# Last head by single token tiles and by halves, and units 1 and 2 with VectorE in GpSimd's place

## The chip, the cores and the metric

One Trainium2 chip, a program on all 8 of its cores, which exchange nothing. Each core has TensorE (PE, with its weight loads PEld), VectorE (DVE), ScalarE (ACT), GpSimd (POOL), SyncE (SP, which here issues every load and store), an SBUF of 128 partitions and a PSUM of 8 banks. The metric is the device time in microseconds of the slowest core.

## The reference

A trunk of two layers on x of 1 x 1024 x 1024, fp32. `c` is the conditioning vector; `h` the residual stream.

```python
shift, scale, gate = split(silu(c) @ a_ada_w + a_ada_b, 3)
u = rms_norm(h, g) * (1 + scale) + shift
q, k, v, z = split(u @ a_w_in, 4)                 # 8 heads, 2 sub-heads of 64 each
q, k = rms_norm(q), rms_norm(k)                   # by sub-head
s_j = q_j k_j^T / 8 - slope * dist                # causal, ALiBi slope halves from head to head
a = softmax(s_0) - lam * softmax(s_1)
o = rms_norm(a @ v, subln) * 0.8 * silu(z)        # 128 columns a head
h = h + gate * (o @ a_w_out)
k2, v2 = split((rms_norm(h) * (1 + kv_scale) + kv_shift) @ w_kv, 2)
# layer 1: 16 heads, window of 128, sinks, only queries and gate projected; reads k2, v2
q, z = split((rms_norm(h) * (1 + b_scale) + b_shift) @ b_w_in, 2)
h = h + b_gate * ((attend(rms_norm(q), rms_norm(k2), v2) * silu(z)) @ b_w_out)
```

## The kernel before

Each core returns one tile of 128 tokens. For that it needs layer 0's output for two tiles, its own (t = 0) and the one before it, the halo (t = 1), and the keys and values of all eight. Both tiles' rows are the first two of the core's ordering of tokens.

**Units.** Layer 0 is a loop over units u = 0 to 7, one for each head. Unit u projects queries, gate, keys and values of head u (`project(u, i, chunks)` for the eight token tiles i, eight chunks of 128 channels each), while the attention of head h = u - 1 is woven between the projections on PE. fp32 products are made from two parts: a chunk k of weights is loaded (`load_w`), its high part is written by ScalarE (`split_high(k)`) and its low part, raw less high, by VectorE or GpSimd (`split_low`, line 408), and `three` issues three matmuls (lines 587 to 589). Chunk 8u + c is chunk c of unit u; 64 to 79 are the output projection's. The two semaphores `w_low` (even and odd k) count low parts in order, so a split that changes its engine needs a wait at the seam. A new chunk takes the ring slot of the one eleven before it, and its load waits for the low part of the one four before it (SP's queue is in order: weights and modulation blocks alternate in it).

**A head.** ScalarE copies a projection out of PSUM (`copy_out`), squares it (`squares(g)`), VectorE sums by sub-head (`group_sums(g)`), ScalarE starts the reciprocal root (`roots(g)`), VectorE ends it and scales queries and keys (`group_norm(g)`). g = 2h is for queries and the first four key tiles, g = 2h + 1 for the rest. PE turns them (`turn_queries`, line 615; `turn_keys(g)`, line 626), and high and low parts come from ScalarE (`queries_high`, `keys_high`) and VectorE (`queries_low`, `keys_low`, line 1433). `scores(h, t, c)` waits for these and for the maxima of the scores before. `masked_max` (VectorE, line 1449) adds the distance bias, `exps` (ScalarE) makes exponentials and their sum, `combine(h, t)` (VectorE, line 1466) the difference of the two softmaxes. `turn_weights(h, t)` (PE, line 651) and `weights_out` (ScalarE) turn these, `weigh(h, t)` (PE, line 660) multiplies by the values. `out_squares`, `out_variance`, `out_roots`, `out_norm` norm the result and multiply it by the gate (`ob`, line 1481); `turn_out` (PE, line 669), `out_high` and `out_low` leave it as the left operand `oT` of the output projection. The bias is halved once for each head (`halve(h)`, GpSimd, line 533), after the maxima of the head before.

**The last head and the seam to layer 1.** After unit 7 PE makes the output projection's products with `out_a(t, half, heads)` for the heads that are done, between the steps of head 7; when both token tiles of head 7 are normed and turned, `out_a(t, half, (7,))` closes y. `gate_as_rows` (line 783) turns the gate into rows, ScalarE copies them to `gtab`. `gated(t)` and `residual(t)` (lines 1685 and 1690) form the new rows `h1`, `row_squares` to `row_normed` norm them, `turn_rows(t)` (line 835) turns them, and from there come the inputs `ub` of layer 1's projection and `ukv` of the shared keys and values. `project_b` (line 844) is that projection; `keep_clock(3, 8)` (line 689) issues eight products of the identity that nobody reads. The loads for `project_b` wait in SP's queue for low parts, then for `proj` 64, then for `weighed` 16, then for slots of the ring.

All order is written out by hand: each engine has its own list of calls, and semaphores tie them.

## Time and profile before

| | us |
|---|---|
| two timed runs | 462.94 and 463.39, median 463.17 |
| the profiled execution, its own time | 464.77 |
| its span, core 1, the slowest | 463.0 |
| spans of cores 0 to 7 | 458.8, 463.0, 458.6, 460.3, 456.6, 460.7, 459.2, 459.0 |
| mean granted clock of core 1, lowest and highest of the other cores | 0.985, 0.993, 0.999 |

The time is that of the slowest core with the launch around its span (464.77 against 463.0). All rows below are core 1's of the profiled execution, unless a group names core 0. In a timeline each row has start, duration, engine, line, operation, output and inputs, their shapes and count; the bracket at its end is the idle time of the engine before it and what ended it. Durations of matmuls include their drain, so the next one starts before a row's end.

### The profile page before, as it was taken

The page shows a single profiled execution, that of the slowest core. Times are in us where ns is not written, and L with a number is a line of the kernel's source. Part 1 is how long each engine was busy: PE and PEld are TensorE (multiplying, and loading weights), DVE is VectorE, ACT ScalarE, POOL GpSimd, SP SyncE. Part 2 cuts the span into 40 slices and gives each one's busy share as a digit, 9 for nine tenths or more (in the row PEclk, how much of TensorE's full clock was granted, in tenths as well). Part 3 has the DMA queues.
Part 4 walks back from the last instruction along what each step waited for, and adds up shares of the span by engine and source line. Part 5 has one row for each costly group of instructions (what it writes and reads, how often), then busy time and mean ns, then how long its engine had stood idle before and what let it go on. Part 6 is the DMA issues. An engine that isn't in the chain of part 4 may idle for free.

```text
span 463.0 us, 7617 instructions; the slowest of 8 cores (456.6 to 463.0 us)
## 1 busy us (share of the span) xinstructions
PE 436.9 (94%) x2728; PEld 372.9 (81%) x2728; DVE 338.3 (73%) x729; ACT 255.8 (55%) x598; POOL 89.4 (19%) x86
## 2 busy tenths in 40 slices
PE   5889999999899999999999999999998998999996
PEld 4788888898699789889979978996996786564762
DVE  2569996687787989789798888979867835333542
ACT  5657766665465545655646464655655836314730
POOL 0000044043013203402310340321033270000110
PEclk9977999999899999999999999999999999999999
DMA  8999951042443742673464365247315979940001
GB/s 229 319 326 310 319 182 63 24 132 70 142 136 105 214 150 87 194 230 115 158 208 137 114 205 182 92 161 221 120 38 163 316 231 290 330 190 1 1 0 47
DMA packets 28133, 75.85 MB, mean 164 GB/s; under 512 B 3008, under 2 KB 3264, under 8 KB 27840
## 3 DMA queue, kind: packets, MB, share of 16 engines
q1 hardware_dynamic: 28096, 75.37, 51.5%
q8 instruction: 22, 0.36, 0.3%
q14 instruction: 15, 0.12, 0.1%
HBM read 74.84 MB, written 0.52 MB: 163 GB/s over the span
## 4 chain that ended last, share of the span: by engine, by line
PE 60%; DVE 24%; ACT 6%; DMA 5%; issue 3%; SPq 1%; DVEq 0%; ACTq 0%
PE ps L587 10%; PE ps L589 10%; PE ps L588 10%; PE ps L844 9%; DVE w_lo L408 6%; PE ps L660 5%; DMA ada<-ada_w 3%; PE ps L651 3%; DVE adabuf L1375 2%; PE ps L641 2%; PE ps L642 2%; DVE e L1449 2%; DVE ada L1375 2%; DMA raw<-w_all 2%; PE ps L918 2%
## 5 line engine op out<-in xcount | busy, mean ns | idle before, releaser
L587 PE MATMUL ps<-w_hi,u_hi 128*128 128x256 f32 (+1 forms) x512 | 164.6, 322 | 4.0 <-DVE u_lo L402 1.6
L588 PE MATMUL ps<-w_lo,u_hi 128*128 128x256 f32 (+1 forms) x512 | 159.6, 312 | 0.0
L589 PE MATMUL ps<-w_hi,u_lo 128*128 128x256 f32 (+1 forms) x512 | 159.5, 311 | 0.0
L587 PEld LDWEIGHTS ps<-w_hi,u_hi 128*128 128x128 f32 x512 | 98.3, 192 | 13.9 <-DVE w_lo L408 4.7
L588 PEld LDWEIGHTS ps<-w_lo,u_hi 128*128 128x128 f32 x512 | 98.3, 192 | 5.6 <-issue 0.5
L589 PEld LDWEIGHTS ps<-w_hi,u_lo 128*128 128x128 f32 x512 | 98.2, 192 | 5.5
L1375 DVE CUSTOM_DVE_ANT_0 adabuf<-adabuf,c_silu,prm 128x1024 f32<-128x1024 f32 x52 | 81.8, 1576 | 0.0
L408 POOL TENSOR_TENSOR w_lo<-raw,w_hi 128x512 fp32r<-128x512 f32 x31 | 45.8, 1477 | 68.8 <-ACT w_hi L975 68.8
L975 ACT ACTIVATE w_hi<-raw 128x512 fp32r<-128x512 f32 x68 | 40.7, 623 | 18.7 <-DMA raw<-w_all 18.5
L1027 ACT ACTIVATE e<-e,negm 128x1024 f32<-128x1024 f32 (+1 forms) x31 | 33.8, 1092 | 27.7 <-DVE negm L1449 27.7
L993 ACT ACTIVATE st<-ps 128x256 f32<-128x256 f32 x64 | 24.2, 388 | 30.5 <-PE ps L589 30.4
L408 DVE TENSOR_TENSOR w_lo<-raw,w_hi 128x512 fp32r<-128x512 f32 x37 | 33.6, 913 | 2.9 <-ACT w_hi L975 2.6
L660 PE MATMUL ps<-st,aT 128*128 128x128 f32 x226 | 27.7, 275 | 0.0
L660 PEld LDWEIGHTS ps<-st,aT 128*128 128x128 f32 x226 | 26.6, 192 | 0.0
L641 PE MATMUL ps<-kk,qst 128*128 128x512 f32 (+1 forms) x64 | 25.7, 402 | 0.4 <-DVE negm L1449 0.4
L1449 DVE CUSTOM_DVE_ANT_0 e<-ps,bias,negm 128x512 f32<-128x512 f32 x31 | 22.0, 747 | 3.3 <-PE ps L642 3.0
L642 PE MATMUL ps<-kk,qst 128*128 128x512 f32 (+1 forms) x64 | 24.3, 380 | 0.0
L1433 DVE TENSOR_TENSOR kk<-ps,kk 64x512 fp32r<-64x512 f32 x16 | 10.9, 684 | 16.1 <-ACT kk L1020 16.1
L1449 DVE CUSTOM_DVE_ANT_0 e<-ps,bias 128x512 f32<-128x512 f32 (+1 forms) x31 | 18.8, 625 | 5.3 <-PE ps L642 3.5
L712 PE MATMUL ps<-x_diag,x_row 128*128 128x128 f32 x128 | 17.1, 296 | 3.6 <-DVE x_in L1511 1.9
L712 PEld LDWEIGHTS ps<-x_diag,x_row 128*128 128x128 f32 x128 | 16.4, 209 | 5.1 <-DVE x_diag L1501 2.8
L1466 DVE SCALAR_TENSOR_TENSOR e<-e,ratio 128x1024 f32<-128x1024 f32 (+1 forms) x15 | 19.2, 1277 | 0.5
(218 smaller groups left out, 696.6 us busy)
## 6 DMA issues: line engine op xcount, KB each, us to landing
adabuf<-ada_w SPq DMA_DIRECT2D x52, 512.0 KB, 3.8
raw<-w_all SPq DMA_DIRECT2D x68, 256.0 KB, 3.9
ada<-ada_w SPq DMA_DIRECT2D x12, 512.0 KB, 13.2
wb_ring<-w_b SPq DMA_DIRECT2D x12, 512.0 KB, 12.4
x_row<-x_rows SPq DMA_DIRECT2D x8, 512.0 KB, 9.5
raw_out<-w_all SPq DMA_DIRECT2D x4, 512.0 KB, 7.7
raw<-w_b SPq DMA_DIRECT2D x4, 512.0 KB, 12.3
wb_u<-w_b SPq DMA_DIRECT2D x4, 512.0 KB, 13.7
```

The lines of the kernel that those rows point to most:

```text
L408: eng.tensor_tensor(w_lo[:, w_slot(k), :], raw_chunk(k), w_hi[:, w_slot(k), :].bitcast(F32), ALU.subtract).then_inc(w_low[k % 2], 1)
L587: pe.matmul(o, s_hi, w_hi[:, s, t], start=start, stop=False)
L588: pe.matmul(o, s_hi, w_lo[:, s, t], start=False, stop=False)
L589: return pe.matmul(o, s_lo, w_hi[:, s, t], start=False, stop=stop)
L641: pe.matmul(o, qst[:, 0, 2 * t + s, :], kk[:, s, lo:hi], start=True, stop=False)
L642: mm = pe.matmul(o, qst[:, 1, 2 * t + s, :], kk[:, s, lo:hi], start=False, stop=True)
L660: mm = pe.matmul(weighed_out(h, t), turned_weights(h, t)[:, j * P:(j + 1) * P], st[:, V0 + NT * (h % 2) + j, :], start=(j == t), stop=(j = ...
L844: mm = pe.matmul(ps[:, bank, :], rows[:, c, :], wb_chunk(n), start=(c == 0), stop=(c == KD - 1))
L975: act.activation(w_hi[:, w_slot(k), :], raw_chunk(k), ACT.Copy).then_inc(w_high[k % 2], 1)
L1027: act.activation(e, e, ACT.Exp, scale=-1.0, bias=negm[:, t, s:s + 1], accum_out=lsum[:, t, s:s + 1]).then_inc(exped, 1)
L1375: dve.tensor_tensor_reduce(weights, weights, c_silu[:, :], 1.0, prm[:, C_ADAB + j:C_ADAB + j + 1], ALU.mult, ALU.add, mod[:, j:j + 1]).the ...
L1449: dve.tensor_tensor_reduce(e, ps[:, score_bank(h, t, c) + s, lo - FW * c:hi - FW * c], bias[:, t, lo:hi], -1.0, negm[:, t, 2 + s:3 + s] if ...
```

## The change

It has two parts that share no code.

**Units 1 and 2.** VectorE takes the halvings of the bias for heads 0 and 1 and the splits of chunks 16, 20, 22 and 23, which GpSimd had; it had 17, 19 and 21 before, and GpSimd keeps 18. On ScalarE `keys_high(0)` goes ahead of `copy_out(1, 0)` and `keys_high(1)` ahead of a split; the splits 19 and 20 go ahead of the weights' copy, `copy_out(1, 7)` with its squares and roots into unit 1's list. On VectorE the norm of group 3 goes from the head of unit 2 to the end of unit 1, ahead of the output norm of head 0.

**The last head.** `roots(15)` goes ahead of `split_high(71)`, `group_norm(15)` ahead of VectorE's split of 71, `combine(7, 1)` ahead of the split of 77. The last head's output is normed, turned and split by single tiles (`last_out_...`, new): the core's tile first, with `turn_weights(7, 1)` on PE behind `weigh(7, 0)`, then gate and y; `weigh(7, 1)` and the halo's products follow, and the halo's norm lies behind the core tile's rows. The new rows are made and squared by halves of 512 columns (`gated_rows`). The turned weights of the halo go to the place of the keys. `keep_clock` and its call are removed.

```diff
-        aT_last = over(late_at[0] - 8 * KB, "aT_last", [P, SEQ])
+        aT_last = over(kk_at, "aT_last", [P, SEQ])
...
             gate_clamp(0)
             split_low(pool, 2 * KD - 2)
-            halve(0)
             gate_silu(0)
-            split_low(pool, 2 * KD)
             for u in range(1, A_HEADS):
                 gate_clamp(u)
                 gate_silu(u)
                 if u == 1:
+                    pool.wait_ge(w_low[0], KD + 1)
                     split_low(pool, 2 * KD + 2)
-                halve(u)
-                for k in range(8 * (u + 1) + (4 if u == 1 else 0), 8 * (u + 2), 2):
-                    split_low(pool, k)
-                if u == 1:
-                    last = 8 * (u + 2) - 1
-                    pool.wait_ge(w_low[1], last // 2)
-                    split_low(pool, last)
+                else:
+                    halve(u)
+                    pool.wait_ge(w_low[0], 4 * (u + 1))
+                    for k in range(8 * (u + 1), 8 * (u + 2), 2):
+                        split_low(pool, k)
...
+            def turn_last_out(t):
+                pe.wait_ge(o_done, 2 * A_HEADS - 1 + t)
+                pe.wait_ge(o_split, A_HEADS - 1)
+                pe.transpose(ps[:, B_OUT, (2 + t) * P:(3 + t) * P], ob[:, t, :], ident[:, :]).then_inc(o_turned, 1)
...
             out_a(0, 1, range(0, 3))
             turn_weights(h, 0)
-            out_a(0, 1, range(3, 6))
+            out_a(0, 1, range(3, 5))
+            weigh(h, 0)
             turn_weights(h, 1)
-            weigh(h, 0)
+            out_a(0, 1, range(5, 6))
+            turn_last_out(0)
+            pe.wait_ge(gate_cols, 1)
+            pe.wait_ge(a_copied, 2 * A_HEADS)
+            gate_as_rows(range(KD)).then_inc(gate_rows, 1)
             out_a(0, 1, range(6, h))
-            weigh(h, 1)
-            out_a(1, 1, range(0, 2))
-            pe.wait_ge(gate_cols, 1)
-            gate_as_rows(range(KD)).then_inc(gate_rows, 1)
-            turn_out(h)
-            out_a(1, 1, range(2, 4))
             pe.wait_ge(o_split, A_HEADS)
             for half in range(2):
                 out_a(0, half, (h,)).then_inc(y_mm, 1)
-            out_a(1, 1, range(4, h))
+            weigh(h, 1)
+            out_a(1, 1, range(0, 4))
...
-            keep_clock(3, 8)
             turn_rows(0)
+            turn_last_out(1)
+            out_a(1, 1, range(4, h))
+            pe.wait_ge(o_split, A_HEADS + 1)
             for half in range(2):
                 out_a(1, half, (h,)).then_inc(y_mm, 1)
...
             split_high(2 * KD)
+            keys_high(0)
             copy_out(1, 0)
-            keys_high(0)
             copy_out(1, 1)
+            keys_high(1)
             split_high(2 * KD + 1)
-            keys_high(1)
             copy_out(1, 2)
...
             copy_out(1, 6)
+            for k in range(2 * KD + 3, 2 * KD + 5):
+                split_high(k)
             weights_out(0, 1)
             keys_high(2)
-            for k in range(2 * KD + 3, 3 * KD - 1):
+            copy_out(1, NT - 1)
+            squares(3)
+            for k in range(2 * KD + 5, 3 * KD - 1):
                 split_high(k)
             out_squares(0, 1)
+            split_high(3 * KD - 1)
+            roots(3)
             out_roots(0)
...
             squares(2 * h + 1)
+            roots(2 * h + 1)
             split_high(k + 7)
-            roots(2 * h + 1)
...
             split_high(k + 14)
-            weights_out(h, 1)
             split_high(k + 15)
             out_squares(h, 0)
-            out_squares(h, 1)
-            out_roots(h)
-            out_high(h)
+            last_out_roots(0)
+            weights_out(h, 1)
+            last_out_high(0)
...
             row_squares(0)
             row_seeds(0)
+            out_squares(A_HEADS - 1, 1)
             row_normed(0)
+            last_out_roots(1)
+            last_out_high(1)
...
+            def halve(h):
+                if h == 0:
+                    dve.wait_ge(dist_loaded, 16)
+                else:
+                    dve.wait_ge(maxed, 8 * h)
+                    dve.wait_ge(halved, h)
+                dve.tensor_scalar(bias[:, :, :], bias[:, :, :], 0.5, None, ALU.mult).then_inc(halved, 1)
...
+            halve(0)
             group_sums(0)
...
             keys_low(0)
+            dve.wait_ge(w_low[0], KD)
+            split_low(dve, 2 * KD)
             keys_low(1)
...
             queries_low(1)
+            split_low(dve, 19)
+            halve(1)
             keys_low(2)
-            split_low(dve, 19)
-            split_low(dve, 21)
+            group_sums(3)
+            dve.wait_ge(w_low[0], KD + 2)
+            for k in range(20, 24):
+                split_low(dve, k)
+            group_norm(3)
             out_variance(0)
             out_norm(0)
...
             combine(h, 0)
+            combine(h, 1)
             split_low(dve, k + 13)
...
-            combine(h, 1)
...
-            out_variance(h)
-            out_norm(h)
-            out_low(h)
-
-            def gated(t):
+            def last_out_norm(t):
+                h, n, w = A_HEADS - 1, A_HEADS - 1 + t, slice(t, t + 1)
+                newton(ovar, oy0, oysq, oyh, ors, w, o_seed, n + 1, o_newton, 2 * n, o_root)
+                dve.wait_ge(o_root, n + 1)
+                dve.wait_ge(z_gated, h + 1)
+                dve.wait_ge(o_turned, h)
+                dve.scalar_tensor_tensor(out=ob[:, t, :], in0=weighed_out(h, t), scalar=ors[:, w],
+                                         in1=zs[:, h % 2, t, :], op0=ALU.mult, op1=ALU.mult).then_inc(o_done, 1)
...
+            last_out_variance(0)
+            last_out_norm(0)
+            last_out_low(0)
+
+            def gated_rows(t):
                 dve.wait_ge(gate_done, 1)
+                dve.wait_ge(xr_loaded, 16)
                 for half in range(2):
-                    dve.wait_ge(y_mm, 2 * t + half + 1)
+                    n = 2 * t + half + 1
+                    dve.wait_ge(y_mm, n)
                     f = slice(half * FW, (half + 1) * FW)
                     bank = ((0, 6), (1, 2))[t][half]
                     dve.tensor_tensor(h1[:, t, f], ps[:, bank, :], gtab[:, 0, f], ALU.mult).then_inc(y_gated, 1)
+                    dve.wait_ge(y_gated, n)
+                    dve.tensor_tensor(h1[:, t, f], h1[:, t, f], xr[:, t, f], ALU.add).then_inc(h_done, 1)
...
-            gated(0)
-            residual(0)
+            gated_rows(0)
             row_variance(0)
             row_roots(0)
+            last_out_variance(1)
+            last_out_norm(1)
             dve.wait_ge(h_turned, 1)
...
+            last_out_low(1)
+            gated_rows(1)
```

## Rows read from the trace of the kernel before

**Rows 1.** The page, part 1: busy us (share of span) and instructions.
```profile
PE 436.9 (94%) x2728; PEld 372.9 (81%) x2728; DVE 338.3 (73%) x729; ACT 255.8 (55%) x598; POOL 89.4 (19%) x86
```

**Rows 2.** The page, part 4: the chain that ended last, by engine.
```profile
PE 60%; DVE 24%; ACT 6%; DMA 5%; issue 3%; SPq 1%; DVEq 0%; ACTq 0%
```

**Rows 3.** Timeline of PE, units 1 and 2: start us, duration us, operation.
```profile
84.13 0.63 PE L626 MATMUL ps<-ident,st 128*128 128x128 f32 x4 [0.76 <-DVE kk L1434]
...
102.77 0.64 PE L615 MATMUL ps<-ident,qd 128*128 128x128 f32 x4
...
104.87 0.98 PE L651 MATMUL ps<-ident,e 128*128 128x128 f32 x7 [0.39 <-DVE e L1466]
...
116.20 0.50 PE L587 MATMUL ps<-w_hi,u_hi 128*128 128x512 f32 x1 [0.82 <-POOL w_lo L408]
...
118.40 1.12 PE L626 MATMUL ps<-ident,st 128*128 128x128 f32 x4 [1.22 <-DVE st L1422]
```

**Rows 4.** Timeline of PE, last head and halfway into the next layer.
```profile
357.96 0.66 PE L626 MATMUL ps<-ident,st 128*128 128x128 f32 x4 [2.03 <-DVE st L1422]
...
367.94 1.09 PE L651 MATMUL ps<-ident,e 128*128 128x128 f32 x8 [0.38 <-DVE e L1466]
...
378.83 0.44 PE L669 MATMUL ps<-ident,ob 128*128 128x128 f32 x2 [0.65 <-DVE ob L1481]
...
383.91 1.95 PE L689 MATMUL ps<-ident 128*128 128x128 f32 x16
...
387.31 1.09 PE L835 MATMUL ps<-ident,h_hat 128*128 128x128 f32 x8 [1.45 <-ACT h_hat L1250]
...
389.63 3.59 PE L844 MATMUL ps<-raw,ub 128*128 128x512 f32 x8
...
397.37 3.60 PE L844 MATMUL ps<-wb_late,ub 128*128 128x512 f32 x8
```

**Rows 5.** Timeline of ScalarE before the second turning of keys.
```profile
80.61 0.28 ACT L987 ACTIVATE st<-ps 128x128 f32<-128x128 f32 x1 [1.64 <-PE ps L626]
...
81.36 0.60 ACT L1019 ACTIVATE kk<-ps 64x512 fp32r<-64x512 f32 x1
```

**Rows 6.** Timeline of VectorE in unit 1, a root step.
```profile
99.88 1.89 DVE L1368 SCALAR_TENSOR_TENSOR n_yh<-n_ysq,n_var 128x12 f32<-128x12 f32 x1
```

**Rows 7.** Timeline of GpSimd in unit 1, the halving.
```profile
99.85 1.90 POOL L533 TENSOR_SCALAR bias<-bias 128x2048 f32<-128x2048 f32 x1 [2.13 <-DVE negm L1449]
```

**Rows 8.** Timeline of VectorE in the tail.
```profile
368.40 0.69 DVE L1669 COPY gcol<-mod 128x1024 f32<-128x1024 f32 x1
...
378.16 0.61 DVE L1481 SCALAR_TENSOR_TENSOR ob<-ps,o_rs,zs 128x128 f32<-128x128 f32 x2
...
381.45 1.30 DVE L1685 TENSOR_TENSOR h<-ps,gtab 128x512 f32<-128x512 f32 x2 [1.16 <-PE ps L589]
...
382.79 1.23 DVE L1690 TENSOR_TENSOR h<-h,xr 128x1024 f32<-128x1024 f32 x1
```

**Rows 9.** Splits by engine: count, ns min/median/max, first and last start.
```profile
L408 DVE TENSOR_TENSOR w_lo<-raw,w_hi x37: 678/686/1772, 29.2 to 356.0; 128x512 fp32r<-128x512 f32 x37
L408 POOL TENSOR_TENSOR w_lo<-raw,w_hi x31: 1274/1297/2065, 64.8 to 351.0; 128x512 fp32r<-128x512 f32 x31
```

**Rows 10.** Core 1, two stretches: busy us of engines, clock, DMA, GB/s.
```profile
117.00:122.00 5.00, 3.78 (x13) 3.19 (x13) 3.61 (x8) 2.56 (x8) 0.00 (x0) 0.66 0.49 134
24.00:40.00 16.00, 15.17 (x80) 13.59 (x81) 11.51 (x24) 11.40 (x16) 0.00 (x0) 0.68 1.02 327
```

**Rows 11.** The first stretch on core 0, same columns.
```profile
117.00:122.00 5.00, 4.67 (x24) 3.86 (x25) 4.18 (x7) 1.69 (x4) 0.00 (x0) 1.00 0.33 114
```

**Rows 12.** Timeline of ScalarE, squares of the last head's second output tile.
```profile
375.95 0.28 ACT L1043 ACTIVATE junk<-ps 128x128 f32<-128x128 f32 x1 [1.89 <-PE ps L660]
```

**Rows 13.** Timeline of GpSimd in the tail, the bias steps of layer 1.
```profile
372.11 7.70 POOL L575 TENSOR_SCALAR bias_b<-dist 128x256 f32<-128x256 f32 x16
```

**Rows 14.** Timeline of SyncE's queue, first load behind the last weighing.
```profile
375.94 0.80 SPq L438 DMA_DIRECT2D wb_late<-w_b  x2
```

More of the change, by code:

```diff
@@ L684, in out_a @@
                 return mm
-            def keep_clock(bank, n):
-                for _ in range(n):
-                    pe.matmul(ps[:, bank, 0:P], ident[:, :], ident[:, :], start=True, stop=True)
             pe.wait_ge(s_const, 3)
@@ L1177, in _ @@
                 h, k = u - 1, 8 * u
[L1178 to L1181 removed]
+                if u > 2:
+                    copy_out(u - 1, NT - 1)
+                    squares(2 * h + 1)
+                    split_high(k + 7)
+                    roots(2 * h + 1)
                 copy_out(u, 0)
```

72 lines of the change are left out of this document (44 added, 28 removed).

## Prediction

> **What bounds the kernel now.** The page's first part comes first: TensorE (PE) is busy for 94% of the span, more than any other engine [rows 1]. The chain that ended last agrees: 60% of it is PE, 24% VectorE (DVE), 6% ScalarE [rows 2]. So an edit pays only where PE stands still and the edit takes away what it waits for. The timeline of PE, read for its bracketed idle times, gives the places. In units 1 and 2 the slowest core, core 1, has four that the change touches: 0.76 us before the second turning of keys, 0.39 before the weights of the halo tile are turned, 0.82 before the last chunk of unit 2's first projection, 1.22 before the turning of keys that follows it [rows 3]. Together 3.19; as the page counts an idle time from the modelled end of a pipelined matmul, each is some 0.15 longer from start to start (estimate), so 3.8. The tail, from the turning of the last head's weights at 367.94 to the first product of the next layer at 389.63, has 0.65 and 1.45, and 1.95 of spare products on the identity; ahead of it lie 2.03 before the last turning of keys [rows 4].
>
> **Units 1 and 2.** The wait of 0.76 ends with the low parts of the keys, and their high parts on ScalarE start only at 81.36: the released ScalarE first copies out a projection, from 80.61 [rows 5]. The change puts `keys_high(0)` ahead of that copy. This is 0.75 us earlier, as much as PE waited; the copy delayed by it feeds no instruction before unit 1's keys and values are read, so it costs nothing. The 0.76 goes.
>
> The 0.39 ends with `combine(0, 1)` on DVE, late because of the row before it there: a reciprocal-root step on 12 columns, 1.89 us [rows 6]. At the same instant GpSimd began to halve the bias, 1.90 us [rows 7]. The two end together, so DVE was held by GpSimd. The change gives the halving to DVE, behind `queries_low(1)`, so this hold goes. DVE's own halving of 128x2048 has no row: the cheap bound is twice the copy of 128x1024, 2 x 0.69; the dear one is twice a 1024-column two-operand pass, 2 x 1.23 [rows 8]. I take 1.4, since a scale by a constant is nearest to the copy. It runs while DVE would wait for ScalarE's keys (about 2.5 us here by my order of both queues); without that cover `scores(1, 0, 0)` would wait for the keys' low parts.
>
> The 0.82 ends with GpSimd's split of chunk 23, the 1.22 with the norm of keys that DVE reached late. Both come of sharing seven splits between engines that hold each other: a split costs DVE 0.69 alone and up to 1.77 beside GpSimd, and GpSimd 1.30 [rows 9]. After the change DVE does all of 16 to 23 but 18. I put the new queues on a clock that starts at `turn_queries(1)`: ScalarE's splits 19 and 20 end at 2.7, inside its wait for turned weights; DVE has 19 at 2.8, the halving at 4.1, `keys_low(2)` from 4.9 (ScalarE) to 6.3. PE ends `weigh(0, 1)` at 6.2, so it waits 0.2 to 0.3 there: a new wait, charged. DVE then has the sums of the keys until 7.2, splits 20 to 23 until 9.7 (0.6 each, start to start), the norm until 11.0. PE wants chunk 23 at 12.2 and the turned keys at 12.9, where it stood at 15.6 before (102.77 to 118.40, [rows 3]). Both waits go with 2 us to spare. Queued on DVE behind the wait for chunk 23 are that norm, the output norm of head 0 and unit 2's first two maxima. That chunk's load is also earlier, since SP waits only for split 19. Sum: 3.8 - 0.3 - 0.2 for uncertain estimates = 3.3.
>
> There is a second price there. Over 117 to 122 core 1 was granted 0.66 of full clock, so part of it at the lower of the two levels, 1.2 GHz; core 0, with the same waits, had 1.00 [rows 10, 11]. 5 us x 0.34 is 1.7, of which some 0.2 fell in idle time: 1.5 us. It should not recur if the two waits go. For core 1: 4.8.
>
> **The last turning of keys.** The 2.03 comes of `roots(15)` behind `split_high(71)`, which waits for a load. Moved ahead of it, the norm is ready before PE gets there. What is late next are the keys' high parts on ScalarE: splits 72 and 73 remain ahead of them and wait for a load issued only when the projections end. I find 0.5 us left on core 1, 0 where that load is later.
>
> **The tail.** From 367.94 to 389.63 are 21.7 us; less 0.65, 1.45 and the 1.95 dropped, 17.6 is work that stays [rows 4]. Three waits enter. (a) `turn_last_out(0)`: the turning of seven weight tiles (0.8, estimate from the eight at 387.31) and three products of some 0.23 are now all that PE has behind `weigh(7, 0)`, 1.5 us [rows 4]. The chain against it: 0.3 to the squares, 2.2 from these to the scaled output (375.95 to 378.16), 0.35 for one tile: 2.85 [rows 12, 8]. Wait 1.3. (b) `turn_rows(0)`: two products with the gate of 0.65 and two additions of 0.6 by halves end 2.2 after the second y; the last addition before ended at 384.02 and the rows were turned at 387.31, 3.3 us, less about half a squaring pass, 0.5 [rows 8, 4]. That is 5.0, against `weigh(7, 1)` and twelve products, 4.3. Wait 0.7. (c) `turn_last_out(1)` needs the halo's root and scaling, which DVE and ScalarE do only behind the core tile's rows: 0.6 beyond the turned rows, and `out_a(1, 1, 4..6)` stands behind it. So 17.6 + 2.6 = 20.2, a gain of 1.5. Bounds: 0 if (a) and (b) are each 0.7 longer, 2.7 if (a) is free of GpSimd and (c) is hidden.
> GpSimd's sixteen bias steps, 0.48 each, ran from 372.11 to 379.81 [rows 13], beside the chain of (a), whose 2.2 holds what they cost it; beside the gate and residual none ran before (381.45, [rows 8]). Now the first half's addition comes about when they end, so it may be held by one step: 0.5, inside the bounds.
> The Trainium skill (GPSIMD Engine Reference, Key points) says that GpSimd shares its SBUF interfaces with VectorE and contends with its instructions in a two-port mode or with two SBUF inputs. The addition is of that kind; by that rule (b) is 1.2 and the sum 458.5. Rows 6 and 7 agree with it.
> Loads: SP waits for `weighed` 16 before the next projection's pairs, at 375.94 before, about 4 us later from the turned weights now, and the ring's loads queue behind it [rows 14]. Their first use was at 397.37 [rows 4], 21 us later; 4 us less of cover and 1.5 of an earlier use leave 16, so I take them as hidden; a landing later than 16 us would cost its excess. The halo's squares use a gap of ScalarE while DVE finishes a root.
>
> **Sum.** 4.8 + 0.5 + 1.5 = 6.8, from the profiled execution's own 464.77 (its span is 463.0): 458.0. The two timed runs have a median of 463.17, 1.6 lower, about the one clock loss that a run may lack; 463.17 - 5.3 = 457.9. I predict **458.0 us**, 1.1% less. Two per cent, 9.3 us, is about what a measurement of this kernel can tell from no change.
>
> **Rivals.**
> DVE becomes the bound in unit 2: if the halving takes 2.5 and two or three splits still meet GpSimd at 1.77, the norm is ready 3 us late, 1 us past its cover, and 0.5 more goes at `scores(1, 0, 0)`: 459.5. For it: DVE's queue is in order and gets 4 splits and the halving. Against: GpSimd has none of those splits left. Chance 0.15.
> The tail gives nothing or the clock takes it: the spare products are gone, and waits (b) and (c) lie within 2.5 us, as 0.82 and 1.22 lay within 3 us where core 1 lost 1.5: 459.5. Against: core 0 lost none there, and PE kept its clock through 2.03 before the last keys. Chance 0.13.
> Slower: the same gate, place `turn_rows(0)`, but the lower level held through the next projections. Each microsecond at 1.2 GHz costs half of one; the 5.2 us that a run without the old clock loss gains are lost from 10.4 us on. On core 1 the stretch 24 to 40 ran at 0.68 for 16 us [rows 10], a loss of 5.1: 463.1; held for 20 us after the turned rows it would be 468. Against: that stretch had long waits, the projections have none. Chance 0.05.
> The Trainium skill (TensorE: Matmul & The Clock Gate, What's actually happening) has the throttled state as the default that activity releases; by that rule dropping filler products before a wait speaks for this rival and the one before. The trace agrees on core 1 and not on core 0 [rows 10, 11].
> More: the tail's 2.7, a whole 3.8 and an earlier chain ahead of it give 455.5; with every other core equally better up to 453. Chance 0.11, 0.04 of it beyond 2%.
>
> **How the numbers follow.** The forecast has 0.56, with 456.4 to 459.2 as its own range (tail 0 to 2.7, halving 1.4 to 2.5). The range takes in both 459.5 cases and half of the last: 455.3 to 461.0. Faster by over 2%: 0.04; slower by over 2% (472.4) needs the gate's rival at its worst, some 29 us at the lower level, 0.01; within: 0.95.
>
> **What would show it.** PE's idle times at the second turning of keys, at chunk 23 and at the turning behind it gone, and a wait of about 0.25 before `scores(1, 0, 0)`; no root step of DVE over 0.5 us before unit 2; clock 1.00 there on all cores; before the last keys no wait, but one at the last scores; in the tail three waits of 1.3, 0.7 and 0.6, and 20.2 from the turned weights to the next layer. It is wrong if a core's clock falls after `turn_rows(0)`, if DVE's norm of unit 2's keys ends after PE's projection, or if the time given back turns up as waits for loads in later units.

## The result, and the profile after

The changed kernel takes 457.48 us (median), the kernel before 463.98: a ratio of 0.987 with a 95% interval of 0.985 to 0.989, so 6 us less (5.0 to 7.1 of 464). Ratios, here and below, leave out executions in which the cores of a die ran longer at a lower clock. The prediction was 458.0, in a range of 455.3 to 461.0. The profiled execution took 456.87, its cores have spans of 450.7 to 454.5 us; the rows below are of the longest, core 3.

TensorE (PE) is still the bound. Here is part 1 of the page after, beside [rows 1]: busy us, share of the span, instructions.

```profile
PE 431.0 (95%) x2712; PEld 367.0 (81%) x2712; DVE 339.5 (75%) x744; ACT 256.0 (56%) x605; POOL 80.0 (18%) x80
```

**Units 1 and 2.** The timeline of PE in the changed kernel, core 3 (start, duration, operation, in brackets the idle time before it). The second, third and last line answer to the three turnings of [rows 3], the fourth is the first scores of head 1.

```profile
75.15 0.60 PE L609 MATMUL ps<-ident,qd 128*128 128x128 f32 x4
...
81.74 0.63 PE L620 MATMUL ps<-ident,st 128*128 128x128 f32 x4
...
101.90 0.93 PE L645 MATMUL ps<-ident,e 128*128 128x128 f32 x7
...
106.48 0.47 PE L635 MATMUL ps<-kk,qst 128*128 128x512 f32 x1
...
112.95 0.60 PE L620 MATMUL ps<-ident,st 128*128 128x128 f32 x4
```

None of these lines has a bracket: the 0.76, 0.39, 0.82 and 1.22 us of before are gone, on all eight cores. From the first turning of queries to unit 1's second turning of keys it takes 37.80 us (75.15 to 112.95); before it was 41.68, from the row below on core 1 to the 118.40 of [rows 3].

```profile
76.72 0.60 PE L615 MATMUL ps<-ident,qd 128*128 128x128 f32 x4
```

Over all cores of both profiles this stretch is 37.78 to 37.82 and 41.66 to 41.89. So it is worth reading to a tenth, where spans of eight cores lie 4 to 6 us apart. Not all of the 3.9 is kept: right behind the stretch, PE reaches unit 2's turned weights (`turn_weights(1, 0)`) 11.0 us later on every core, where it took 10.7 on the six cores of before that kept their clock; the 0.3 goes just ahead of unit 2's first scores, in waits too short for a bracket. Up to these turned weights it is 48.8 in place of 52.4 (52.6 on one of the six), so 3.6 us.

VectorE's timeline there, core 3 of after: the root step that [rows 6] showed at 1.89 us, the halving in its new place, the keys' low parts behind it with the idle time that was left, the four splits, and the last step of the norm of unit 1's keys.

```profile
97.50 0.17 DVE L1388 SCALAR_TENSOR_TENSOR n_yh<-n_ysq,n_var 128x12 f32<-128x12 f32 x1
...
103.15 1.22 DVE L1462 TENSOR_SCALAR bias<-bias 128x2048 f32<-128x2048 f32 x1
104.99 0.69 DVE L1453 TENSOR_TENSOR kk<-ps,kk 64x512 fp32r<-64x512 f32 x1 [0.61 <-ACT kk L1015]
105.69 0.69 DVE L1454 TENSOR_TENSOR kk<-ps,kk 64x512 fp32r<-64x512 f32 x1
...
107.21 2.50 DVE L409 TENSOR_TENSOR w_lo<-raw,w_hi 128x512 fp32r<-128x512 f32 x4
...
110.22 0.69 DVE L1442 TENSOR_TENSOR st<-st,n_rs 128x512 f32<-128x512 f32 x1
```

The root step takes 0.17, and the norm ends at 110.91, 2.0 us before PE wants the keys.

The clock answers to [rows 10]: busy us of the engines in two stretches of core 3, then PEclk, DMA share and GB/s.

```profile
108.00:116.00 8.00, 8.00 (x40) 6.66 (x39) 7.24 (x21) 3.09 (x11) 0.00 (x0) 1.00 0.55 131
116.00:124.00 8.00, 7.88 (x48) 6.84 (x47) 7.29 (x17) 3.15 (x8) 0.40 (x1) 1.00 0.67 196
```

1.00 twice, and on all other cores too. Before, cores 1 and 3 fell below 1.00 there, and their next unit's stretch from the turning of keys to the turned weights took 12.2 us where the six others took 10.7.

**The last head.** PE's timeline on core 3 of after, for [rows 4].

```profile
348.92 0.60 PE L620 MATMUL ps<-ident,st 128*128 128x128 f32 x4
...
354.10 0.47 PE L635 MATMUL ps<-kk,qst 128*128 128x512 f32 x1 [1.59 <-issue]
...
360.99 1.09 PE L645 MATMUL ps<-ident,e 128*128 128x128 f32 x8 [0.56 <-DVE e L1494]
...
367.66 0.33 PE L669 MATMUL ps<-ident,ob 128*128 128x128 f32 x1 [0.88 <-DVE ob L1721]
...
376.16 1.09 PE L828 MATMUL ps<-ident,h_hat 128*128 128x128 f32 x8 [0.90 <-ACT h_hat L1267]
377.46 0.33 PE L669 MATMUL ps<-ident,ob 128*128 128x128 f32 x1 [0.20 <-DVE ob L1721]
...
381.08 2.31 PE L837 MATMUL ps<-raw,ub 128*128 128x512 f32 x5
```

The last turning of keys has no wait now, but the last scores have one: 1.59, with "issue" for a releaser, since a wait for two semaphores is not put down to either. ScalarE's timeline of the same core says which:

```profile
350.34 1.15 ACT L970 ACTIVATE w_hi<-raw_out 128x512 fp32r<-128x512 f32 x2 [1.43 <-DMA raw_out<-w_all]
351.40 0.57 ACT L1014 ACTIVATE kk<-ps 64x512 fp32r<-64x512 f32 x1
351.99 0.59 ACT L1015 ACTIVATE kk<-ps 64x512 fp32r<-64x512 f32 x1
```

Two splits stood 1.43 us for their load, and the keys' high parts stand behind them. From the turned weights (360.99) to the next layer (381.08) are 20.09 us; on the eight cores 20.07 to 20.18, and 21.69 to 21.76 before. What lies behind that is unchanged (73.4 us on core 3, 73.4 on core 1 before).

### The profile page after: what moved, and what is told of

Its sections match the earlier page's. It is cut to its first block, busy times and chain, and to the rows that moved or that the text cites. A ratio compares the mean times of both kernels' runs of the same rounds, so it can differ in the third digit from the quotient of the medians.

```text
span 453.3 us, 7613 instructions; the slowest of 8 cores (450.7 to 454.5 us)
## 1 busy us (share of the span) xinstructions
PE 431.0 (95%) x2712; PEld 367.0 (81%) x2712; DVE 339.5 (75%) x744; ACT 256.0 (56%) x605; POOL 80.0 (18%) x80
## 4 chain that ended last, share of the span: by engine, by line
PE 62%; DVE 22%; ACT 6%; DMA 5%; issue 3%; SPq 1%; DVEq 0%; ACTq 0%
PE ps L581 11%; PE ps L583 11%; PE ps L582 11%; PE ps L837 9%; DVE w_lo L409 6%; PE ps L654 5%; DMA ada<-ada_w 3%; PE ps L645 3%; DVE adabuf L1395 2%; PE ps L635 2%; PE ps L636 2%; DVE ada L1395 2%; DVE e L1477 2%; PE ps L913 2%; PE ps L842 2%
## 5 line engine op out<-in xcount | busy, mean ns | idle before, releaser
L409 POOL TENSOR_TENSOR w_lo<-raw,w_hi 128x512 fp32r<-128x512 f32 x27 | 39.0, 1445 | 58.3 <-ACT w_hi L970 58.3
L534 POOL TENSOR_SCALAR ez<-ez 128x256 f32<-128x256 f32 x8 | 3.4, 426 | 100.0 <-ACT st L988 100.0
L705 PEld LDWEIGHTS ps<-x_diag,x_row 128*128 128x128 f32 x128 | 14.7, 192 | 6.0 <-DVE x_diag L1529 5.0
```

Of the source, the lines that this page charges most:

```text
L409: eng.tensor_tensor(w_lo[:, w_slot(k), :], raw_chunk(k), w_hi[:, w_slot(k), :].bitcast(F32), ALU.subtract).then_inc(w_low[k % 2], 1)
```

## The experiments

Every kernel ran beside the kernel before: units_alone to halve_twice on one chip, splits_back to keys_first on a second, the last four experiments (after_again, order_alone, keys_free and all_three) on a third. In the table "units" is the stretch from the first turning of queries to unit 1's second turning of keys, "last keys" that from the last turning of keys to the turned weights of the last head, and "tail" from there to the first product of the next layer: lowest and highest of the eight cores of the profiled execution, us. Ratios are to the kernel before, with their 95% intervals; the last keys of 13.07 us and more are taken up with the clock, further below.

| kernel | ratio | units | last keys | tail |
|---|---|---|---|---|
| before | 1 | 41.66-41.89 | 9.97-11.57 | 21.69-21.76 |
| after | 0.987 (0.985-0.989) | 37.78-37.82 | 9.92-12.07 | 20.07-20.18 |
| units_alone | 0.992 (0.989-0.996) | 37.78-37.84 | 9.97-11.27 | 21.70-21.73 |
| last_head_alone | 0.995 (0.993-0.997) | 41.67-41.75 | 9.92-12.28 | 20.06-20.13 |
| halve_back | 0.992 (0.989-0.995) | 39.44-39.48 | 9.81-13.40 | 19.87-20.16 |
| halve_twice | 0.989 (0.985-0.992) | 38.42-38.48 | 9.81-13.41 | 19.85-20.11 |
| splits_back | 0.987 (0.985-0.989) | 38.29-38.33 | 9.94-12.07 | 19.87-20.11 |
| bias_late | 0.985 (0.982-0.988) | 37.76-37.83 | 9.92-13.74 | 19.53-19.62 |
| fill_waits | 0.986 (0.982-0.989) | 37.77-37.82 | 9.73-13.70 | 18.83-19.12 |
| keys_first | 0.986 (0.984-0.988) | 37.79-37.82 | 10.28-11.45 | 19.95-20.17 |
| after_again | 0.987 (0.984-0.990) | 37.79-37.84 | 9.92-12.86 | 19.85-20.12 |
| order_alone | 0.992 (0.989-0.994) | 39.43-39.52 | 9.98-12.33 | 19.87-20.18 |
| keys_free | 0.984 (0.982-0.987) | 37.77-37.82 | 10.59-11.33 | 19.92-20.18 |
| all_three | 0.981 (0.979-0.984) | 37.76-37.81 | 10.76-11.16 | 18.64-18.72 |

**The two halves of the change, each alone.** units_alone is the kernel before with the hunks of the three queues of units 1 and 2 (halvings, splits, keys' high parts, sums and norms); last_head_alone the kernel before with all others.

> The kernel before with the change of units 1 and 2 alone (GpSimd's splits and halvings to VectorE, keys' high parts ahead of a copy); the last head as before. Nothing is left out. Theory: the four idle times of 0.76, 0.39, 0.82 and 1.22 us go on every core, none returns later, no core shows a clock below 1.00 there, and the last head keeps its 21.7 us and its 0.2 to 2.0 us before the last turning of keys: 3.3 us less on a core that kept its clock before, 4.8 on one that did not, so 459 to 461 us. Rival, the tail carries the gain: 462.5 us or more, with the time that units 1 and 2 give back turned into waits for loads in later units.

> The kernel before with the change of the last head alone (its tiles, gate and rows, the root of the last keys ahead of a split); units 1 and 2 as before. Nothing is left out. Theory: 20.1 us from the turned weights to the next layer where 21.7 were, and 0.5 us or nothing before the last keys: 1.5 to 2.0 us less, 462 us; the four idle times of units 1 and 2 stay, and some cores still show a clock below 1.00 at 112 to 124 us. Rival, the tail gives nothing by itself and was shortened by what the earlier units leave: 464 us, and 21.7 us in the tail.

Measured: 0.992 is 3.6 us less, 0.995 is 2.4 less; together the 6.0 of the whole. The stretches show it without noise: units_alone has after's 37.8 and before's 21.7, last_head_alone has before's 41.7 and after's 20.1. What units 1 and 2 keep in units_alone up to unit 2's turned weights is again 3.6 us (48.8 for 52.4), the same as by its ratio, and the rival that the tail carries all is out. In last_head_alone core 1 fell to a clock of 0.82 over 112 to 120 us; in units_alone none did there.

**The halving back on GpSimd.**

```diff
                 if u == 1:
+                    halve(u)
                     pool.wait_ge(w_low[0], KD + 1)
                     split_low(pool, 2 * KD + 2)
...
             split_low(dve, 19)
-            halve(1)
```

> The kernel after with one step undone: the halving of the bias for head 1 is on GpSimd again, right behind the second maxima, as before; all splits stay on VectorE. Nothing is left out. Theory, GpSimd holds VectorE: the root step on 12 columns that starts beside the halving takes 1.9 us where it takes 0.17, the combination of the halo's weights ends 1.7 us later, and TensorE waits 0.4 to 0.7 us before it turns the halo's weights; VectorE is rid of 1.2 us of halving, which lay under a wait for ScalarE, so nothing is won back: 0.5 us more than the changed kernel, 458.0. Rival, the root step was late by its place in the queue alone: it stays at 0.2 us, no wait before the halo's weights, and the time of the changed kernel or up to 0.3 us less.

Measured: 0.992, and 1.65 us more in the units' stretch. VectorE's root steps, GpSimd beside them, and PE behind them (core 0):

```profile
96.88 1.89 DVE L1388 SCALAR_TENSOR_TENSOR n_yh<-n_ysq,n_var 128x12 f32<-128x12 f32 x1
98.80 1.24 DVE L1391 SCALAR_TENSOR_TENSOR n_rs<-n_yh,n_y 128x12 f32<-128x12 f32 x1
```

```profile
96.85 1.90 POOL L530 TENSOR_SCALAR bias<-bias 128x2048 f32<-128x2048 f32 x1 [3.37 <-DVE negm L1477]
98.72 1.29 POOL L409 TENSOR_TENSOR w_lo<-raw,w_hi 128x512 fp32r<-128x512 f32 x1
```

```profile
100.82 0.66 PE L609 MATMUL ps<-ident,qd 128*128 128x128 f32 x4 [0.90 <-DVE qd L1437]
...
102.94 0.98 PE L645 MATMUL ps<-ident,e 128*128 128x128 f32 x7 [0.40 <-DVE e L1494]
```

The hold is shown: 0.17 us of work takes 1.89 beside a halving of 1.90. The wait of 0.40 before the halo's weights is back on every core, but another of 0.88 before the turning of queries was not expected. It comes of where this experiment put the halving: ahead of GpSimd's split 18, which in the kernel before ran ahead of the root steps and now holds the second of them for 1.24. With a wait of 0.51 before the next scores (118.06) it is 2.0 us more up to unit 2's turned weights (50.8 for 48.8), where 0.5 was expected; the ratios differ by 2.3, with intervals of over 1 us each.

**The halving at double cost.**

```diff
+                if h == 1:
+                    dve.tensor_scalar(bias[:, :, :], bias[:, :, :], 2.0, None, ALU.mult).then_inc(doubled, 1)
+                    dve.wait_ge(doubled, 1)
+                    dve.tensor_scalar(bias[:, :, :], bias[:, :, :], 0.25, None, ALU.mult).then_inc(halved, 1)
+                    return
                 dve.tensor_scalar(bias[:, :, :], bias[:, :, :], 0.5, None, ALU.mult).then_inc(halved, 1)
```

> The kernel after, with the halving of the bias for head 1 done on VectorE in two passes (by 2, then by 0.25), so at double cost, 1.2 us more. Nothing is left out. Theory, the halving lies under VectorE's wait for the keys' high parts, of which 0.6 us is left: TensorE waits about 0.6 us before the first scores of head 1, the norm of unit 1's keys ends 0.6 us later and still 1.5 us before TensorE wants it, so 0.6 us more, 458.1. Rival, VectorE is the bound in unit 2: the whole 1.2 us shows at the turning of keys too, and the kernel is 1.2 to 2 us longer.

Measured: a wait of 0.54 before the first scores of head 1 on every core, 0.66 us more in the stretch, and no wait at the turning of keys. So in the changed kernel the halving's 1.22 us lie under VectorE's wait for ScalarE, of which 0.61 is left, and VectorE is not the bound of unit 2.

**Two splits back on GpSimd.**

```diff
-                    split_low(pool, 2 * KD + 2)
+                    for k in range(2 * KD + 2, 3 * KD, 2):
+                        split_low(pool, k)
...
-            for k in range(20, 24):
+            for k in range(21, 24, 2):
                 split_low(dve, k)
```

> The kernel after with one step undone: the low parts of chunks 20 and 22 are on GpSimd again, VectorE keeps 21 and 23; the halving stays on VectorE and the norm of unit 1's keys stays where the change put it, ahead of the output norm and the maxima. Nothing is left out. Theory of the prediction, the two idle times of 0.82 and 1.22 us came of the two engines holding each other over these splits: splits of VectorE beside GpSimd's take 1.2 to 1.8 us again and TensorE waits 0.5 us or more at the chunks 22 and 23 or at the turning of the keys: 0.5 to 1.5 us more than the changed kernel. Rival, they came of the order (the norm behind the maxima, chunk 23 behind a second split on GpSimd): the splits are held as much, but the norm still ends by 111.5 on the clock of the changed kernel's profile, where TensorE wants it at 112.9, and no idle time comes back: the time of the changed kernel within 0.4 us.

Measured: the changed kernel's 0.987, and 0.5 us more in the stretch, all of it one wait of 0.38 inside the first scores of head 1; none at chunk 22 or 23 or the turning of keys. VectorE and GpSimd on core 0:

```profile
103.61 2.33 DVE L1463 TENSOR_SCALAR bias<-bias 128x2048 f32<-128x2048 f32 x1
```

```profile
103.56 1.29 POOL L409 TENSOR_TENSOR w_lo<-raw,w_hi 128x512 fp32r<-128x512 f32 x1 [7.76 <-ACT w_hi L971]
```

The halving starts 0.05 us behind GpSimd's split and takes 2.33: its own 1.22 and 1.11 of the split's 1.29. The rival holds: what is held here is the halving, not splits, and the late part of the queue is under cover.

**Before's sharing in after's order.** The halving for head 1 and the splits 20, 22 and 23 on GpSimd, 19 and 21 on VectorE, as before (only the halving stands ahead of split 18, as in halve_back); ScalarE's squares and roots and VectorE's sums and norm stay where the change put them.

```diff
                 if u == 1:
+                    halve(u)
                     pool.wait_ge(w_low[0], KD + 1)
-                    split_low(pool, 2 * KD + 2)
+                    for k in range(2 * KD + 2, 3 * KD, 2):
+                        split_low(pool, k)
+                    pool.wait_ge(w_low[1], KD + 3)
+                    split_low(pool, 3 * KD - 1)
...
-            halve(1)
...
-            for k in range(20, 24):
-                split_low(dve, k)
+            split_low(dve, 21)
```

> The kernel after with the sharing of units 1 and 2 as before: the halving for head 1 and the low parts of chunks 20, 22 and 23 on GpSimd, 19 and 21 on VectorE; the places of the keys' high parts, of the sums and the norm of unit 1's keys and of ScalarE's squares and roots stay as the change put them. Nothing is left out. Theory, GpSimd's holds are most of it: from the first turning of queries to the second turning of unit 1's keys it takes 2.6 to 3.1 us more than in the changed kernel (41.7 were before, of which 0.76 is the keys' high parts), with TensorE waiting at chunk 23 or at the turning behind it. Rival, the order is half of it: only what the two single steps cost comes back, 1.65 and 0.48, 2.1 us together, with no wait at chunk 23.

Measured: 0.992, and 1.66 us more in the stretch: halve_back's 1.65 and nothing else. Behind the stretch there is halve_back's wait before the next scores again, 0.45 to 0.71. GpSimd's last two splits take 3.02 us and hold a step of VectorE's root, yet PE turns the keys without an idle time, on every core (core 0 of order_alone):

```profile
110.87 3.02 POOL L409 TENSOR_TENSOR w_lo<-raw,w_hi 128x512 fp32r<-128x512 f32 x2 [3.05 <-ACT w_hi L973]
```

```profile
112.69 1.22 DVE L1391 SCALAR_TENSOR_TENSOR n_yh<-n_ysq,n_var 128x8 f32<-128x8 f32 x1
114.14 0.69 DVE L1445 TENSOR_TENSOR st<-st,n_rs 128x512 f32<-128x512 f32 x1
```

```profile
103.34 0.65 PE L612 MATMUL ps<-ident,qd 128*128 128x128 f32 x4 [0.88 <-DVE qd L1440]
...
116.54 0.60 PE L623 MATMUL ps<-ident,st 128*128 128x128 f32 x4
```

The norm ends at 114.83, 1.7 us before PE turns the keys. What differs from the kernel before is the order in two queues. These are ScalarE's rows, VectorE's, and GpSimd's of chunk 23 on core 1 of the kernel before, and then ScalarE's wait on core 0 of order_alone:

```profile
112.84 0.20 ACT L1047 ACTIVATE o_y<-o_var 128x2 f32<-128x2 f32 x1 [2.29 <-DVE o_var L1472]
...
113.58 0.63 ACT L1000 ACTIVATE sq<-st 128x512 f32<-128x512 f32 x1
114.12 0.62 ACT L975 ACTIVATE w_hi<-raw 128x512 fp32r<-128x512 f32 x1
```

```profile
109.40 3.33 DVE L408 TENSOR_TENSOR w_lo<-raw,w_hi 128x512 fp32r<-128x512 f32 x2
...
113.90 0.61 DVE L1481 SCALAR_TENSOR_TENSOR ob<-ps,o_rs,zs 128x128 f32<-128x128 f32 x2
114.42 0.69 DVE L1449 CUSTOM_DVE_ANT_0 e<-ps,bias 128x512 f32<-128x512 f32 x1
...
115.64 0.68 DVE L1405 TENSOR_REDUCE n_ssum<-sq 128x8 f32<-128x512 f32 x1
```

```profile
114.88 1.27 POOL L408 TENSOR_TENSOR w_lo<-raw,w_hi 128x512 fp32r<-128x512 f32 x1 [2.69 <-ACT w_hi L975]
```

```profile
114.94 0.20 ACT L1045 ACTIVATE o_y<-o_var 128x2 f32<-128x2 f32 x1 [3.03 <-DVE o_var L1503]
```

Before, ScalarE stood 2.29 us for the output's variance, which VectorE reached late behind two held splits (3.33 us for two; the changed kernel takes 2.50 for four). Behind that wait stood the squares of unit 1's keys and the split of chunk 23; GpSimd's low part waited for that split and ended at 116.15, where PE's wait of 0.82 ends. The 1.22 has VectorE's own order to it: the sums of the keys, from which the norm follows, stood behind the output's norm and unit 2's first two maxima and start at 115.64 without an idle time, 1.4 us after their squares were done (114.21). In order_alone ScalarE's wait is longer, 3.03, and costs nothing, since the split and the squares are ahead of it, and the sums and the norm are ahead of the output's norm.

**GpSimd's bias steps later.**

```diff
             pool.wait_ge(dist2_loaded, 16)
+            pool.wait_ge(h_normed, 4)
```

> The kernel after with GpSimd's sixteen bias steps of the next layer held back until the core tile's rows and the halo's are normed (some 20 us later), so that none runs beside VectorE's work on the last head's outputs and gated rows. Nothing is left out. Theory, the steps hold VectorE: the addition that took 0.91 us takes 0.69, the small steps of the last head's root 0.16 in place of 0.24 to 0.33, and the waits before the last head's output and before the turned rows shrink by 0.2 to 0.5 together, the time by as much. Rival by the rule of shared interfaces taken whole: the held work sums to a bias step in each of the two chains, 0.5 us each, and 1 us goes. Third, the steps only meet VectorE's work of the next layer instead: the two waits shrink and the stretch from there to the end grows by as much.

Measured: 19.6 us in the tail in place of 20.1, and no more behind it (72.9 to 73.6). The waits on core 3 are 0.63 before the last output and 0.69 before the turned rows where 0.88 and 0.90 were. The addition, first in after (core 3), then in bias_late (core 3):

```profile
371.12 0.91 DVE L1745 TENSOR_TENSOR h<-h,xr 128x512 f32<-128x512 f32 x1
```

```profile
369.99 0.69 DVE L1746 TENSOR_TENSOR h<-h,xr 128x512 f32<-128x512 f32 x1
```

So the steps held VectorE for some 0.25 us in each chain: half a step, the first theory.

**Products into the two waits.**

```diff
-            out_a(0, 1, range(5, 6))
+            out_a(0, 1, range(5, h))
             turn_last_out(0)
...
-            out_a(0, 1, range(6, h))
...
-            out_a(1, 1, range(0, 4))
+            out_a(1, 1, range(0, 5))
...
-            out_a(1, 1, range(4, h))
+            out_a(1, 1, range(5, h))
```

> The kernel after with two of TensorE's products put into the two waits of the last head: the halo-free product of head 6, second half, goes ahead of the turning of the core tile's output, and the halo's product of head 4 ahead of the turned rows. Nothing is left out. Theory, the waits are a fixed chain on VectorE and ScalarE and any ready product fits into them: 0.88 becomes 0.2, 0.90 becomes 0.2 to 0.3, the 0.20 behind stays, and from the turned weights to the next layer it takes 18.9 us in place of 20.1: 1.1 us less. Rival, what follows is bound by the low parts of the same output or by the halo's root, so the products moved ahead are missed behind them: the idle time turns up before the last head's own products, and less than 0.4 us is won.

Measured: 19.02 us in the mean (18.83 to 19.12) in place of after's 20.10; the waits are 0.2, 0.2 and 0.2 (none over 0.26 on any core), and none came behind them.

**The last keys.** keys_first moves ScalarE's work alone; keys_free also moves VectorE's split 73 (`split_low(dve, k + 9)`) behind the first two maxima of the last scores.

```diff
             split_high(k + 7)
-            for j in range(8, 10):
-                split_high(k + j)
             keys_high(2 * h + 1)
-            split_high(k + 10)
             out_high(h - 1)
-            for j in range(11, 14):
+            for j in range(8, 14):
                 split_high(k + j)
```

> The kernel after with ScalarE's high parts of the last keys, and of head 6's output, ahead of its splits 72 and 73, whose load lands late. Nothing is left out. Theory, these splits alone make TensorE wait before the last scores: the 1.0 to 1.6 us of idle time that four of eight cores show there go on all, and the slowest cores gain 1 to 1.5 us. Rival, the load is the bound: the splits stand in the way of products behind the scores, which then wait for chunk 72, and at most 0.4 us goes.

> The kernel after with ScalarE's high parts of the last keys and of head 6's output ahead of its splits 72 and 73, and with VectorE's split 73 behind the first two maxima of the last scores in place of ahead of them. Nothing is left out. Theory, the late load reaches the chain by both queues: with ScalarE's alone moved the wait went from the last scores to the turned weights (1.0 to 1.7 us on four cores); with VectorE's moved too it goes there as well, and every core takes 9.9 to 10.3 us from the last turning of keys to the turned weights, 1 to 1.5 us less on the slowest. Rival, the products of chunk 72 themselves wait for the load: 1 us or more of idle time stays, now before the products behind the scores.

Measured: both theories fell short. With keys_first the wait at the last scores is gone on all cores, and four cores wait 1.0 to 1.7 us at the turned weights. With keys_free all eight wait there, 1.07 to 1.80: the last keys take 10.6 to 11.3 us on every core, less than the slowest core of the changed kernel (12.07, and 12.86 in after_again) and more than its best (9.9); the mean of the eight, 10.96, is about that of the changed kernel (10.86, and 11.04 in after_again). On some cores the load is still in the chain, by ScalarE's next splits, which stand ahead of the exponentials (core 5 of keys_free):

```profile
353.07 1.15 ACT L970 ACTIVATE w_hi<-raw_out 128x512 fp32r<-128x512 f32 x2 [0.86 <-DMA raw_out<-w_all]
354.73 1.15 ACT L970 ACTIVATE w_hi<-raw_out 128x512 fp32r<-128x512 f32 x2 [0.51 <-DMA raw_out<-w_all]
355.79 1.14 ACT L1022 ACTIVATE e<-e,negm 128x1024 f32<-128x1024 f32 x1
```

Core 1, where all six splits ran without a gap, waits 1.43 as well; there VectorE's split now lies between the maxima. The two shares were not separated.

**All that won, and after once more.**

> The changed kernel once more, beside the three others of this job. Nothing is left out. Every theory: 0.987 of the kernel before; 37.8 us from the first turning of queries to the turning of unit 1's second keys on every core, 20.1 us from the last turned weights to the next layer. Open is only how far the cores differ between the last turning of keys and the turned weights (9.9 to 12.1 us in the first profile).

> The kernel after with all that won in this study: the keys' high parts and VectorE's split 73 placed as above, TensorE's two products put into the waits of the last head, and GpSimd's bias steps held back behind the normed rows. Nothing is left out. Theory, the parts add up: 1.06 from the products, 0.3 to 0.49 from the bias steps, 0.6 to 1.5 from the keys, so 18.6 us from the turned weights to the next layer and 2 to 3 us less than the changed kernel. Rival, the first two share the same waits: with these at 0.2 us already, the bias steps give nothing more, 19.0 us, and 1.5 to 2 us less in all.

Measured: after_again 0.987, all stretches as in the first profile; its last keys show how far the cores differ, with waits of 1.27 to 2.75 at the last scores on four of them. all_three 0.981 (0.979 to 0.984), by the ratios 2.5 us less than the changed kernel beside it: the tail is 18.67 in the mean, 1.37 less than after_again's 20.04. The products alone gave 1.0 to 1.1, so the bias steps still give 0.3 of their 0.5 where the waits are all but filled. The slowest core's last keys take 11.2 in place of 12.9; that they make up the other 1.1 us is not shown, as from unit 1's second turning of keys to the last turned weights the eight cores take 248.6 us in the mean, and 248.0 in after_again. Its ratio is the lowest of all, with an interval that overlaps that of keys_free.

## Why the prediction was right, and where it was not

**Units 1 and 2, 3.3 forecast, 3.9 measured and 3.6 kept.** Right in sum and for two of the four waits in cause: the keys' high parts ahead of a copy took away the 0.76 in every kernel that has it, and GpSimd's hold made the 0.39 (halve_back brings it back with the 1.89 of [rows 6]). The two charges against it were not needed. The halving took 1.22 us, not 1.4. The Trainium skill (VectorE: DVE Perf Modes, The perf-mode tier table) has 1227 ns for such a scaling of 2048 columns in fp32, and the trace agrees. VectorE had the keys' low parts ready at 106.38, just before PE's first scores at 106.48, so the forecast wait of 0.25 fell away; halve_twice shows that 0.6 us was all the room there was.

**The step that does not hold: why 0.82 and 1.22 went.** The prediction put both down to "sharing seven splits between engines that hold each other" and counted the time won on VectorE's queue. order_alone has this sharing and such holds (1.22 us for a root step), and both waits stay away; in splits_back, with two of the splits shared, too. The order is enough to remove them: ScalarE's split of chunk 23 no longer stands behind its wait for the output's variance, and VectorE's sums and norm of the keys no longer behind the output's norm and two maxima. By the rows the first of these goes with the 0.82 and the second with the 1.22; no kernel had one without the other. The holds had their part in the old order: 3.33 us for two splits is some 2 us too many (estimate, from 2.50 for four), as much as the two waits together. Whether the change of engines alone, in the old order, would have done it too was not tried.

**The clock, 1.5 us on some cores.** The price was right (12.2 against 10.7), and the loss is gone from this place with the two waits: it struck there on 3 of the 16 cores in the two profiles that have them (before, last_head_alone) and on none of 96 in the twelve others. But one reason given against the rival that the clock takes the gain does not hold: that PE kept its clock through 2.03 us before the last keys. In units_alone four cores waited 1.82 to 2.18 us there; two of them kept it, and two went on at the lower level. Core 6, which waited 1.94, and core 1, which waited 2.18:

```profile
352.00:360.00 8.00, 6.91 (x27) 5.63 (x28) 5.63 (x14) 5.00 (x9) 4.03 (x3) 0.79 0.95 276
```

```profile
352.00:360.00 8.00, 7.33 (x35) 6.04 (x36) 6.90 (x16) 6.64 (x12) 4.05 (x3) 1.00 0.95 279
```

Their last keys took 11.25 and 9.97 us: 1.3 for the loss. And the loss has not left the kernel. In the nine kernels with the changed last head and the splits 72 and 73 still ahead of the last keys (after, last_head_alone, halve_back, halve_twice, splits_back, bias_late, fill_waits, after_again, order_alone), 14 of the 72 cores waited 1.86 us or more before the last scores, and six of them fell to the lower level there; their last keys took 13.07 to 13.74 us, the high ends of four rows of the table. Core 7 of halve_twice and core 5 of order_alone both waited 2.21; the first fell and took 13.41 us, the second kept its clock and took 12.32:

```profile
355.00:363.00 8.00, 7.24 (x25) 5.80 (x26) 7.63 (x20) 6.37 (x12) 2.66 (x2) 0.79 1.02 343
```

```profile
357.00:365.00 8.00, 6.82 (x32) 5.44 (x33) 7.62 (x21) 6.44 (x12) 2.72 (x2) 1.00 1.01 329
```

None of the six is in the two profiles of the changed kernel itself, but its waits there (1.03 to 2.75 on eight of sixteen cores) are of this size, so part of what was won in units 1 and 2 is put at risk again at the last scores. So one core's clock in one profile says little, and this term is a chance of the slowest core, not a sum to subtract. The two stretches that repeat give 3.6 + 1.6 = 5.2 us on every core; the ratio's 6.0 leaves 0.8, less than its interval is wide (5.0 to 7.1), for the clock and the last keys together. That the sum of 6.8 came out near is therefore in part luck: two of its terms, 1.5 and 0.5, are not shown in the ratio. The slow rival, a lower clock held through the next layer, appeared in no profile, and without the spare products the granted clock was 1.00 in the tail and over the 30 us behind it on all 96 cores of the twelve kernels that dropped them. (One reason against it misread its row: the stretch from 24 to 40 did not have long waits, as PE was busy for 15.17 of its 16 us [rows 10].) The Trainium skill (TensorE: Matmul & The Clock Gate, What's actually happening), by which the throttled state is the default, spoke for that rival; behind the turned rows the trace does not bear it out.

**The last keys, 0.5 us: not shown.** The mechanism is as forecast: the wait at the last turning of keys went, and turned up at the last scores behind splits 72 and 73. What is left of it cannot be told: from unit 1's second turning of keys to the last turned weights the mean of eight cores is 247.7 us before, 246.8 in after and 248.0 in after_again. The load's landing on each core decides.

**The tail, 20.2 forecast, 20.1 measured.** The sum was right, its three waits less so. From start to start they are 1.05, 1.05 and 0.4 by estimate (0.88, 0.90 and 0.20 in the rows, and the end of the product or turning before), where 1.3, 0.7 and 0.6 were forecast: 2.5 against 2.6. The middle one was too small by 0.35, of which bias_late shows 0.2 to be GpSimd's steps beside the addition. That charge stood in the prediction as a sentence beside the sum; a whole step of 0.5 would have been too much. The loads behind the later weighing stayed hidden, as forecast.

**The hold itself.** A held VectorE instruction waits for GpSimd's whole instruction: 1.89 for 0.17 beside 1.90, 1.24 for 0.17 beside 1.29, 2.33 for 1.22 beside 1.29. The Trainium skill (SBUF — State Buffer, Who interferes with whom) says of VectorE's two-port modes that whoever issues first has the shared ports for the whole instruction and the other one is blocked, and that an instruction with two SBUF inputs contends with GpSimd's reads as well. These three holds agree, the first two with two such inputs, the third a scaling with one.

## What to carry to other kernels

When a wait goes away, ask which of two edits took it: keep the resources as they were and change the order alone, then the other way round; here the first kind showed that the order was enough for two of the waits, and the second is still open. Look in each in-order queue for what stands behind a wait that nobody on the path needs (ScalarE's 2.29 us for an output's variance), and put the needed work ahead of it before moving work between engines. Measure by stretches between two events of the bounding engine on all cores: that of units 1 and 2 repeats to 0.05 us over the cores of the changed kernel, where spans differ by 4. And carry the stretch on to the next such event, since 0.3 of the 3.9 us was lost just behind it.

## What was not expected of the hardware

A VectorE step of 12 columns can cost 1.9 us if it starts beside a long GpSimd instruction, while sixteen short ones (0.48 us each) cost VectorE only some 0.25 us in each of two chains. And waits of the same size took the clock on some cores and left it on others: two of four after 1.82 to 2.18 us (0.79 and 1.00 over 8 us, 1.3 us of time), and six of fourteen after 1.86 to 2.96 us before the last scores (1.1 us of time at a wait of 2.21).
